# Weaving the recurrence of a gated linear layer between the linear products of its projections, on one Trainium2 core

## The chip, the core and the metric

The kernel runs on one core of a Trainium2 chip. The metric is the device time of one execution in microseconds (us), as the median over runs. TensorE multiplies matrices into PSUM banks, VectorE (DVE) and ScalarE (ACT) work on what lies in PSUM and SBUF, GpSimd (POOL) and SyncE (SP) issue transfers here. Each engine has an instruction queue of its own and runs it in the order written; engines wait for each other on semaphores.

## The reference, cut to what matters

The model has two layers; only the first layer's mixer, a gated linear recurrence with eight heads, is touched. For 1152 frames (1024 of a prompt, 8 sequences of 16 of running streams) it computes:

```
proj = h @ w_in                       # h: 1152 x 1024; q, f, i, g: 1024 columns each
fg = lb + (1 - lb) * sigmoid(f);  q = silu(q);  k = 1 - fg;  logf = log(fg);  v = i
# per head (key width 128, value width 128), block by block:
A = einsum('bhtk,bhsk,bhtsk->bhts', qb, kb, decay)
o = einsum('bhts,bhsv->bhtv', A, vb) + einsum('bhtk,bhkv->bhtv', qb * exp(G), S)
S_new = exp(G_last) * S + einsum('bhsk,bhsv->bhkv', kb * exp(G_last - G), vb)
o = rms_norm(o, norm_g) * silu(g)
x = x + o @ w_out
```

## The kernel before

The first phase is `hgrn_phase`. Everything lies with features on partitions and the 1152 frames in three groups of 384 columns (`G = 3`, `GT = 384`), one PSUM bank of 512 words for each: `lin[0..2]`. Five more banks, `rb[0..4]`, serve the recurrence.

A weight matrix comes as slabs of 1024 by 128. A slab is split by ScalarE into a rounded part (`split_hi`, line 196) and by VectorE into the remainder (`split_lo`, line 200), and stands in one of two buffers. A linear product (`Slabs.product`, lines 206 to 208) is three matmuls of 384 columns: high by high, high by low, low by high. A projection of a head takes 24 such products: three groups by eight blocks of the contraction.

The phase is a row of ten bodies, `body(h, par0)`, written out for 0, 1, 8 and 9 and run by a loop over pairs for 2 to 7. Body h does four things on TensorE. (1) For head r = h - 1: nine turns of `k_end` (line 628), the chunk products (line 635: 64 products of 16 columns, each two matmuls in the trace, masked by VectorE at line 506; line 637 for the running streams), the state updates (lines 656 and 660), the outputs (lines 674 to 685) and the sums of squares (lines 696 to 698). (2) For head h - 2: the output projection with its 24 products, each of which VectorE adds to `x` (line 522). (3) For head h: the projections f, v, q and g, in this order of slabs. (4) For head h: nine turns of the values (line 703).

The order on TensorE is written out by hand: turns of `k_end`, all chunk products, 24 products of the output projection, all state updates, projection f, all outputs, projection v, sums of squares, turns of the values, projections q and g. A product n of the output projection waits until VectorE has added product n - 3 (`dve_evac`), since there are three `lin` banks.

VectorE's body begins with the mask of the chunk products (lines 506, 507) and the values spread by stream (line 510); then `split_lo` of slab f, the 24 additions to `x`, the chain of 15 states (line 529), the streams' states (line 536), `split_lo` of slab v, and then the gate work of head h. ScalarE's body begins with the copies of the turned `k_end` (line 413), which wait until VectorE has finished the gate of the last head (line 605); then it splits slab f, whose buffer is free when projection g of the last body is done.

Of the kernel before, what the change touches and what calls it, by code (L numbers as in the profile page):

```python
# [18 lines left out]
ALU = mybir.AluOpType  # L19
# [7 lines left out]
P = 128  # L27
EPS = 1e-6
D = 1024
KB = D // P  # L30
T_PROMPT = 1024
DEC_B = 8
# [193 lines left out]
def hgrn_phase(nc, env, x):  # L226
# [38 lines left out]
    with ExitStack() as ctx:  # L265
# [19 lines left out]

        def k_at(i):
            return NC * SB * i * (i + 1) // 2
# [109 lines left out]
        def _(act):  # L397
# [8 lines left out]

            def body(h, par0):
# [9 lines left out]
                if has(h, 0, 8):  # L417
                    if body_slabs(h):
                        hi(h, par0, 0)
                    hi(h, par0, 1)  # L420
                    base = units_before(h) + (24 if body_slabs(h) else 0)
                    for g in range(G):
                        hold(act, W.units, base + g + 1, tk)
                        act.activation(tmp1[:, g * GT:(g + 1) * GT], lin[g][:, 0:GT], ACT.Exp, scale=-1.0).then_inc(act_evac, 1)
                    hold(act, f_dve, h * 4 + 1, tk)
                    act.activation(tmp1[:, :], tmp2[:, :], ACT.Ln).then_inc(f_act, 1)
                    hi(h, par0, 2)
                    hold(act, f_dve, h * 4 + 2, tk)
                    act.activation(e_end[:, 0:NC], decay[:, CH - 1:T_PROMPT:CH], ACT.Exp)
                    act.activation(e_end[:, NC:NCH], decay[:, T_PROMPT + DEC_T - 1:T:DEC_T], ACT.Exp)  # L430
# [5 lines left out]
                if has(h, 0, 8):  # L436
                    for g in range(G):
                        hold(act, W.units, base + 3 + g + 1, tk)
                        act.activation(turn_rows[:, g * GT:(g + 1) * GT], lin[g][:, 0:GT], ACT.Copy).then_inc(v_rows_set, 1)
                    for g in range(G):  # L440
                        hold(act, v_turned, h * 3 + g + 1, tk)
                        act.activation(vals[:, 3 * g:3 * g + 3, :], lin[g][:, 0:GT], ACT.Copy).then_inc(act_evac, 1)
# [34 lines left out]
        def _(dve):  # L477
# [19 lines left out]
            def body(h, par0):  # L497
                r = h - 1
                if has(h, 1, 9):
# [12 lines left out]
                if has(h, 0, 8) and body_slabs(h):  # L512
                    lo(h, par0, 0)
                if isinstance(h, int) and h == 8:
                    W.split_lo(dve, 39, 1, 1)
                if has(h, 2, 10):
                    dve.drain()
                    for nb in range(KB):
                        for g in range(G):
                            hold(dve, W.units, units_before(h) + nb * G + g + 1, tk)  # L520
                            xs = x[:, nb, g * GT:(g + 1) * GT]
                            dve.tensor_tensor(xs, xs, lin[g][:, 0:GT], ALU.add).then_inc(dve_evac, 1)
# [16 lines left out]
                if has(h, 0, 8):  # L539
                    lo(h, par0, 1)  # L540

# [69 lines left out]
        def _(pe):  # L611
# [5 lines left out]

            def body(h, par0):
                r = h - 1
                has_out = body_slabs(h)  # L620
                first = units_before(h)
                if has(h, 1, 9):
                    hold(pe, f_dve, r * 4 + 4, tk)
                    hold(pe, q_dve, r * 2 + 2, tk)
# [5 lines left out]
                    for c in range(NC):  # L630
                        rows, col = c % 2 * CH, c // 2 * CH
                        for i_ in range(NS):
                            n = SB * (i_ + 1)
                            at = k_at(i_) + c * n
                            pe.matmul(rb[3][rows:rows + n, col + i_ * SB:col + (i_ + 1) * SB], k_mid[:, at:at + n],
                                      q_mid[:, c * CH + i_ * SB:c * CH + (i_ + 1) * SB], start=True, stop=True)
                    pe.matmul(rb[4][:, 0:P], k_mids[:, :], q_mid[:, T_PROMPT:T], start=True, stop=True).then_inc(att_done, 1)
# [13 lines left out]
                if has(h, 1, 9):  # L651
                    hold(pe, turned_out, r + 1, tk)
                    hold(pe, att_masked, r + 1, tk)
                    for c in range(NC):
                        rows = slice(c % 2 * CH, (c % 2 + 1) * CH)
                        i = pe.matmul(ds_at(c), k_endT[rows, c // 2, :], vals[rows, c // 2, :],
                                      start=True, stop=True)
                    i.then_inc(ds_done, 1)
                    hold(pe, v_spread, r + 1, tk)
                    pe.matmul(rb[4][:, :], k_endT[:, NT - 1, :], v_own[:, 0:4, :].rearrange("p b v -> p (b v)"),  # L660
                              start=True, stop=True).then_inc(ds_done, 1)
                if has(h, 0, 8):
                    hold(pe, W.lo_done, slab_no(h, 0) + 1, tk)
                    for g in range(G):
                        if isinstance(h, int) and h == 0:
                            N.wait_group(pe, g)
                        elif isinstance(h, int) and h == 1:
                            pe.wait_ge(act_evac, 12 - 2 + g)
                        else:
                            hold(pe, dve_evac, (h - 1) * 24 - 2 + g, tk)  # L670
                        W.block(pe, lin[g][:, 0:GT], pars(par0, h, 0), h_hi, h_lo, g).then_inc(W.units, 1)
                if has(h, 1, 9):
                    hold(pe, chained, r * 2 + 1, tk)
                    pe.matmul(rb[0][:, :], k_endT[:, NT - 1, :], v_own[:, 4:8, :].rearrange("p b v -> p (b v)"),
                              start=True, stop=True).then_inc(ds_done, 1)
                    for c in range(NC):
                        rows = slice(c % 2 * CH, (c % 2 + 1) * CH)
                        out = rb[1 + c % 2][:, c // 2 * CH:(c // 2 + 1) * CH]
                        pe.matmul(out, vals[rows, c // 2, :], attT[rows, c // 2 * CH:(c // 2 + 1) * CH], start=True, stop=c == 0)
                        if c:  # L680
                            pe.matmul(out, states[:, c - 1, :], q_dec[:, c * CH:(c + 1) * CH], start=False, stop=True)
                    pe.matmul(rb[3][:, 0:P], vals[:, NT - 1, :], attTs[:, :], start=True, stop=False)
                    hold(pe, s_in, (r + 1) * 16, tk)
                    for b in range(DEC_B):
                        i = pe.matmul(rb[3][:, b * DEC_T:(b + 1) * DEC_T], s_old[:, b, :],
                                      q_dec[:, T_PROMPT + b * DEC_T:T_PROMPT + (b + 1) * DEC_T], start=False, stop=b == DEC_B - 1)
                    i.then_inc(o_done, 1)
                if has(h, 0, 8):
                    hold(pe, W.lo_done, slab_no(h, 1) + 1, tk)
                    for g in range(G):  # L690
                        hold(pe, act_evac, h * 12 + g + 1, tk)
                        W.block(pe, lin[g][:, 0:GT], pars(par0, h, 1), h_hi, h_lo, g).then_inc(W.units, 1)
# [6 lines left out]
                if has(h, 0, 8):  # L699
                    for g in range(G):  # L700
                        hold(pe, v_rows_set, h * 3 + g + 1, tk)
                        for tile in range(3):
                            i = pe.transpose(lin[g][:, tile * P:(tile + 1) * P], k_endT[:, 3 * g + tile, :], ident[:, :])
                        i.then_inc(v_turned, 1)
                for k in (2, 3):
                    if has(h, 0, 8):
                        hold(pe, W.lo_done, slab_no(h, k) + 1, tk)
                        for g in range(G):
                            hold(pe, act_evac, h * 12 + 3 * (k - 1) + g + 1, tk)
                            W.block(pe, lin[g][:, 0:GT], pars(par0, h, k), h_hi, h_lo, g).then_inc(W.units, 1)  # L710
# [1599 lines left out]
```

## Time and profile before

| what | value |
|---|---|
| median of 3 runs | 4170.64 us (4170.51 to 4170.9) |
| profiled execution | 4176.33 us, span 4174.8 us |
| TensorE busy | 3778.9 us, 91% of the span |
| VectorE busy | 2151.0 us, 52% |
| ScalarE busy | 1085.9 us, 26% |
| mean granted clock of TensorE | 0.885 |

The span is the time from the first instruction to the last; the profiled execution's own time holds 1.5 us more around it. The granted clock is the share of TensorE's full speed; at each moment it is one of two levels, 1.0 (2.4 GHz) or 0.5 (1.2 GHz). A matmul's row gives its start and how long it was in the pipe; matmuls overlap, so what one costs is the distance to the next start, or a stretch divided by its count.

### The profile page before, as it was taken

What the parts mean: (1) busy time and instruction counts of PE and PEld (TensorE: products, weight loads), DVE (VectorE), ACT (ScalarE), POOL (GpSimd) and SP (SyncE); (2) the same over time, 40 slices, a digit from 0 to 9 for tenths busy, and PEclk for the clock granted to TensorE, in tenths of its full rate; (3) what the DMA queues carried; (4) which work ended last, traced back from release to release, by engine and by line L of the source; (5) the groups of instructions that cost most, each with busy time, mean ns of one, the idle gap of its engine ahead of it and who ended that gap; (6) DMA issues with size and microseconds to landing.
All of it is one profiled execution on the core that took longest, in us unless ns stands there. A gap on an engine that the chain in (4) does not pass through costs nothing. (4 is left out here: it accounts for less than half of the span.)

```text
span 4174.8 us, 55581 instructions
## 1 busy us (share of the span) xinstructions
PE 3778.9 (91%) x19897; PEld 3308.1 (79%) x19897; DVE 2151.0 (52%) x3823; ACT 1085.9 (26%) x1841; POOL 220.7 (5%) x300
## 2 busy tenths in 40 slices
PE   6999999997999999998978678787889799999998
PEld 5988898876999999988964235453448699999997
DVE  5455555545445444455458757775323434444445
ACT  4322222323111111122123234342331311112111
POOL 2000000003000000011000000000000300000000
PEclk8888888888999999999976766666999999999999
DMA  2111111101111111111211100001331111111111
GB/s 82 36 35 34 37 37 37 37 11 33 41 41 46 36 48 39 44 42 53 83 66 41 51 11 11 1 1 58 151 121 41 33 41 41 46 41 46 41 41 58
DMA packets 58107, 187.19 MB, mean 45 GB/s; under 512 B 6984, under 2 KB 23376, under 8 KB 53520
## 3 DMA queue, kind: packets, MB, share of 16 engines
q1 hardware_dynamic: 53216, 165.23, 11.8%
q0 software_dynamic: 4656, 18.65, 1.4%
q8 instruction: 170, 2.79, 0.3%
q14 instruction: 65, 0.53, 0.0%
HBM read 164.28 MB, written 19.57 MB: 44 GB/s over the span
## 5 line engine op out<-in xcount | busy, mean ns | idle before, releaser
L206 PE MATMUL ff0lin<-ff0h_hi,ff0w_hi 128*128 128x384 f32 x1056 | 356.2, 337 | 22.7 <-POOL ff0h_lo L164 14.2
L206 PE MATMUL ff1lin<-ff1h_hi,ff1w_hi 128*128 128x384 f32 x1056 | 356.2, 337 | 22.3 <-POOL ff1h_lo L164 14.4
L207 PE MATMUL ff0lin<-ff0h_lo,ff0w_hi 128*128 128x384 f32 x1056 | 355.4, 337 | 0.0
L208 PE MATMUL ff0lin<-ff0h_hi,ff0w_lo 128*128 128x384 f32 x1056 | 355.2, 336 | 0.0
L207 PE MATMUL ff1lin<-ff1h_lo,ff1w_hi 128*128 128x384 f32 x1056 | 355.1, 336 | 0.0
L208 PE MATMUL ff1lin<-ff1h_hi,ff1w_lo 128*128 128x384 f32 x1056 | 355.0, 336 | 0.0
L206 PE MATMUL hg_lin<-hg_h_hi,hg_w_hi 128*128 128x384 f32 x768 | 270.4, 352 | 16.4 <-POOL hg_h_lo L164 14.5
L207 PE MATMUL hg_lin<-hg_h_lo,hg_w_hi 128*128 128x384 f32 x768 | 264.4, 344 | 0.0
L208 PE MATMUL hg_lin<-hg_h_hi,hg_w_lo 128*128 128x384 f32 x768 | 264.1, 344 | 0.0
L206 PEld LDWEIGHTS ff0lin<-ff0h_hi,ff0w_hi 128*128 128x128 f32 x1056 | 200.3, 190 | 25.1 <-POOL ff0h_lo L164 14.8
L206 PEld LDWEIGHTS ff1lin<-ff1h_hi,ff1w_hi 128*128 128x128 f32 x1056 | 200.2, 190 | 24.8 <-POOL ff1h_lo L164 15.0
L1688 PE MATMUL ap_bank<-c_ident,ap_probs 128*128 128x128 f32 x576 | 130.5, 374 | 92.4 <-ACT ap_probs_t L1746 70.8
L1688 PEld LDWEIGHTS ap_bank<-c_ident,ap_probs 128*128 128x128 f32 x576 | 89.3, 188 | 142.4 <-ACT ap_probs L1755 86.1
L207 PEld LDWEIGHTS ff0lin<-ff0h_lo,ff0w_hi 128*128 128x128 f32 x1056 | 200.3, 190 | 0.0
L208 PEld LDWEIGHTS ff0lin<-ff0h_hi,ff0w_lo 128*128 128x128 f32 x1056 | 200.3, 190 | 0.0
L207 PEld LDWEIGHTS ff1lin<-ff1h_lo,ff1w_hi 128*128 128x128 f32 x1056 | 200.2, 190 | 0.0
L208 PEld LDWEIGHTS ff1lin<-ff1h_hi,ff1w_lo 128*128 128x128 f32 x1056 | 200.0, 189 | 0.0
L974 DVE TENSOR_TENSOR x<-x,ff1lin 128x384 f32<-128x384 f32 x264 | 141.1, 552 | 102.3 <-PE ff1lin L208 99.9
L974 DVE TENSOR_TENSOR x<-x,ff0lin 128x384 f32<-128x384 f32 x264 | 141.1, 552 | 101.8 <-PE ff0lin L208 99.4
L206 PE MATMUL ff1lin<-ff1y_hi,ff1w_hi 128*128 128x384 f32 x528 | 180.1, 341 | 2.5 <-DVE ff1w_lo L200 2.5
L206 PE MATMUL ff0lin<-ff0y_hi,ff0w_hi 128*128 128x384 f32 x528 | 180.1, 341 | 2.5 <-DVE ff0w_lo L200 2.5
L207 PE MATMUL ff1lin<-ff1y_lo,ff1w_hi 128*128 128x384 f32 x528 | 180.1, 341 | 0.0
(347 smaller groups left out, 8275.4 us busy)
## 6 DMA issues: line engine op xcount, KB each, us to landing
ff0raw<-in_weights SPq DMA_DIRECT2D x66, 512.0 KB, 3.5
ff1raw<-in_weights SPq DMA_DIRECT2D x66, 512.0 KB, 3.6
hg_raw<-in_weights SPq DMA_DIRECT2D x40, 512.0 KB, 3.6
as_keys<-in_cache_k SPq DMA_DIRECT2D x16, 1024.0 KB, 4.9
as_vals<-in_cache_v SPq DMA_DIRECT2D x8, 2048.0 KB, 9.2
pj_raw<-in_weights SPq DMA_DIRECT2D x18, 512.0 KB, 4.2
se_keys<-in_cache_ki SPq DMA_DIRECT2D x8, 1024.0 KB, 4.9
x<-in_x SPq DMA_DIRECT2D x3, 1536.0 KB, 9.8
```

Of the source, the lines that this page charges most:

```text
L206: pe.matmul(out, w_hi, x_hi, start=start, stop=False)
L207: pe.matmul(out, w_hi, x_lo, start=False, stop=False)
L208: return pe.matmul(out, w_lo, x_hi, start=False, stop=stop)
L974: dve.tensor_tensor(xs, xs, lin[n % 6][:, 0:GT], ALU.add).then_inc(down_out, 1)
L1688: i = pe.transpose(tr[c // 4][:, c % 4 * P:(c % 4 + 1) * P], probs[:, half, c * P:(c + 1) * P], const["ident"][:, :])
```

## The change

The order of the work changes; the work and its instructions stay the same.

- TensorE: the 65 chunk products are spread over the 24 products of the output projection (two or three after each). The 16 state updates and the streams' update come one after each of the products 1 to 17 of projection f (products are numbered from 0). The outputs (26 parts) come one or two after each of the products 1 to 15 of projection v. The turns of the values come at three places: within projection v, after it, and within projection q. The sums of squares stand after the first group of q.
- The updates that overwrite the bank of the chunk products (`UPDATE_LATE`, chunks 9, 11, 13 and 15) come last among the updates, and only they wait for the mask.
- The wait for the decayed queries (`q_dve`) moves behind the first product of the output projection.
- VectorE: the mask and the spread values go behind the 24 additions to `x`; `split_lo` of slab v comes before the chain of states.
- ScalarE: the copies of the values' rows and turned values are interleaved to match; the two exponentials of the chunk ends (`e_end`) go behind them.

```
+        ATT_PARTS = NC * NS + 1
+        UPDATE_LATE = [c for c in range(NC // 2, NC) if c % 2]
+        UPDATE_ORDER = [c for c in range(NC) if c not in UPDATE_LATE] + UPDATE_LATE
+        UPDATE_PARTS = NC + 1
+        OUTPUT_PARTS = 1 + NC + 1 + DEC_B
+        LAST_OUTPUT = 15
...
                     hi(h, par0, 2)
-                    hold(act, f_dve, h * 4 + 2, tk)
-                    act.activation(e_end[:, 0:NC], decay[:, CH - 1:T_PROMPT:CH], ACT.Exp)
-                    act.activation(e_end[:, NC:NCH], decay[:, T_PROMPT + DEC_T - 1:T:DEC_T], ACT.Exp)
+                    v_rows(h, base, 0)
...
+                    v_tokens(h, 0)
+                    v_rows(h, base, 1)
+                    v_rows(h, base, 2)
+                    v_tokens(h, 1)
+                    v_tokens(h, 2)
+                    hold(act, f_dve, h * 4 + 2, tk)
+                    act.activation(e_end[:, 0:NC], decay[:, CH - 1:T_PROMPT:CH], ACT.Exp)
+                    act.activation(e_end[:, NC:NCH], decay[:, T_PROMPT + DEC_T - 1:T:DEC_T], ACT.Exp)
...
+            def update_part(r, n):
+
+                if n == 0:
+                    hold(pe, turned_out, r + 1, tk)
+                if n == UPDATE_PARTS - 1:
+                    hold(pe, v_spread, r + 1, tk)
+                    pe.matmul(rb[4][:, :], k_endT[:, NT - 1, :], v_own[:, 0:4, :].rearrange("p b v -> p (b v)"),
+                              start=True, stop=True).then_inc(ds_done, 1)
+                    return
+                c = UPDATE_ORDER[n]
+                if c == UPDATE_LATE[0]:
+                    hold(pe, att_masked, r + 1, tk)
+                rows = slice(c % 2 * CH, (c % 2 + 1) * CH)
+                i = pe.matmul(ds_at(c), k_endT[rows, c // 2, :], vals[rows, c // 2, :], start=True, stop=True)
+                if n == NC - 1:
+                    i.then_inc(ds_done, 1)
...
                             W.product(pe, lin[g][:, 0:GT], par0, nb * P, o_hi[:, g * GT:(g + 1) * GT],
                                       o_lo[:, g * GT:(g + 1) * GT], True, True).then_inc(W.units, 1)
...
+                            if has(h, 1, 9):
+                                if n == 0:
+                                    hold(pe, q_dve, r * 2 + 2, tk)
+                                for part in range(ATT_PARTS * n // 24, ATT_PARTS * (n + 1) // 24):
+                                    att_part(r, part)
...
+                        linear(h, par0, 0, kb, g)
+                        if has(h, 1, 9) and 1 <= n <= UPDATE_PARTS:
+                            update_part(r, n - 1)
...
+                        linear(h, par0, 1, kb, g)
+                        if has(h, 1, 9) and 1 <= n <= LAST_OUTPUT:
+                            for part in range(OUTPUT_PARTS * (n - 1) // LAST_OUTPUT, OUTPUT_PARTS * n // LAST_OUTPUT):
+                                output_part(r, part)
+                        if n == 2 * KB + 3:
+                            turn_v(h, 0)
+                    turn_v(h, 1)
```

`att_part`, `output_part` and `turn_v` hold the matmuls of the old lines 635 to 637, 674 to 685 and 703, unchanged; `linear` is one product of a projection.

## Rows read from the trace of the kernel before

**Rows 1.** The page: TensorE's busy time, and its granted clock in 40 slices.

```profile
PE 3778.9 (91%) x19897; PEld 3308.1 (79%) x19897; DVE 2151.0 (52%) x3823; ACT 1085.9 (26%) x1841; POOL 220.7 (5%) x300
...
PEclk8888888888999999999976766666999999999999
```

**Rows 2.** Windows of TensorE over one body: stretch, length, busy (matmuls), granted clock, DMA share, GB/s.

```profile
546.40:576.10 29.70, 26.82 (x212) 0.83 0.06 19
576.10:591.50 15.40, 15.40 (x107) 1.00 0.02 5
591.50:625.30 33.80, 33.80 (x156) 0.75 0.20 63
625.30:653.90 28.60, 28.35 (x161) 1.00 0.11 38
```

**Rows 3.** Windows of TensorE: chunk products twice, outputs twice, products alone.

```profile
547.40:553.00 5.60, 5.60 (x89) 1.00 0.01 3
553.10:556.90 3.80, 3.80 (x42) 0.50 0.00 0
...
591.50:597.30 5.80, 5.80 (x33) 1.00 0.07 28
597.50:611.30 13.80, 13.80 (x52) 0.50 0.19 60
...
628.50:653.90 25.40, 25.23 (x144) 1.00 0.13 43
```

**Rows 4.** Timeline of VectorE and ScalarE at the start of that body: start, length, idle before.

```profile
547.63 1.36 DVE L605 SCALAR_TENSOR_TENSOR hg_gate<-hg_k_endT,hg_gate 128x1152 f32<-128x1152 f32 x1 [4.56 <-ACT hg_k_endT L472]
...
560.97 1.22 DVE L200 TENSOR_TENSOR hg_w_lo<-hg_raw,hg_w_hi 128x1024 fp32r<-128x1024 f32 x1
562.48 1.48 DVE L522 TENSOR_TENSOR x<-x,hg_lin 128x384 f32<-128x384 f32 x3 [0.28 <-issue]
...
549.11 1.25 ACT L413 ACTIVATE hg_k_endT<-hg_rec 128x512 f32<-128x512 f32 x3 [1.62 <-DVE hg_gate L605]
550.24 1.07 ACT L196 ACTIVATE hg_w_hi<-hg_raw 128x1024 fp32r<-128x1024 f32 x1
```

**Rows 5.** Timeline of TensorE in that body.

```profile
546.33 1.14 PE L628 MATMUL hg_rec<-c_ident,hg_k_end 128*128 128x128 f32 x9
...
563.18 0.58 PE L206 MATMUL hg_lin<-hg_o_hi,hg_w_hi 128*128 128x384 f32 x1 [2.88 <-DVE x L522]
...
576.12 2.06 PE L656 MATMUL hg_rec<-hg_v,hg_k_endT 64*128 64x128 f32 x32
578.11 1.13 PE L660 MATMUL hg_rec<-hg_v_own,hg_k_endT 128*128 128x512 f32 x2
...
591.57 1.02 PE L674 MATMUL hg_rec<-hg_v_own,hg_k_endT 128*128 128x512 f32 x2
...
608.04 3.43 PE L685 MATMUL hg_rec<-hg_q_dec,hg_s_old 128*128 128x16 f32 x16
...
627.06 0.39 PE L698 MATMUL hg_rec<-hg_o_work,c_ones_v 128*128 128x128 f32 x2
627.28 1.15 PE L703 MATMUL hg_lin<-c_ident,hg_k_endT 128*128 128x128 f32 x9
```

**Rows 6.** Windows: next output projection; attention, with its costliest group, grouped by line.

```profile
667.20:670.30 3.10, 3.10 (x11) 0.50 0.00 0
...
673.00:675.90 2.90, 2.90 (x9) 0.50 0.56 184
676.00:679.00 3.00, 3.00 (x18) 1.00 0.00 0
...
2814.00:2831.00 17.00, 17.00 (x52) 0.50 0.01 1
...
L1688 PE MATMUL ap_bank<-c_ident,ap_probs 128*128 128x128 f32 x32 | 7.9, 426 | 0.0
```

**Rows 7.** Timeline of VectorE: the chain of states.

```profile
578.72 6.26 DVE L529 SCALAR_TENSOR_TENSOR hg_states<-hg_states,hg_e_end,hg_rec 128x128 f32<-128x128 f32 x15
```

More of the change, by code:

```diff
@@ L498, in body @@
                 r = h - 1
+                if has(h, 0, 8) and body_slabs(h):
+                    lo(h, par0, 0)
+                if isinstance(h, int) and h == 8:
+                    W.split_lo(dve, 39, 1, 1)
+                if has(h, 2, 10):
+                    dve.drain()
+                    for nb in range(KB):
+                        for g in range(G):
+                            hold(dve, W.units, units_before(h) + nb * G + g + 1, tk)
+                            xs = x[:, nb, g * GT:(g + 1) * GT]
+                            dve.tensor_tensor(xs, xs, lin[g][:, 0:GT], ALU.add).then_inc(dve_evac, 1)
                 if has(h, 1, 9):
@@ L511, in body @@
                                       spread(own_b[:, :].unsqueeze(2), [P, DEC_B, P]), ALU.mult).then_inc(v_spread, 1)
[L512 to L522, printed above, removed]
+                if has(h, 0, 8):
+                    lo(h, par0, 1)
                 if has(h, 1, 9):
@@ L650, in body @@
                                       o_lo[:, g * GT:(g + 1) * GT], True, True).then_inc(W.units, 1)
[L651 to L661, printed above, removed]
+                            if has(h, 1, 9):
+                                if n == 0:
+                                    hold(pe, q_dve, r * 2 + 2, tk)
+                                for part in range(ATT_PARTS * n // 24, ATT_PARTS * (n + 1) // 24):
+                                    att_part(r, part)
+                elif has(h, 1, 9):
+                    hold(pe, q_dve, r * 2 + 2, tk)
+                    for part in range(ATT_PARTS):
+                        att_part(r, part)
@@ L672, in body @@
[L672 to L687, printed above, removed]
@@ new lines, in body @@
+                    for n in range(G * KB):
+                        g, kb = divmod(n, KB)
+                        if kb == 0:
+                            if isinstance(h, int) and h == 0:
+                                N.wait_group(pe, g)
+                            elif isinstance(h, int) and h == 1:
+                                pe.wait_ge(act_evac, 12 - 2 + g)
+                            else:
+                                hold(pe, dve_evac, (h - 1) * 24 - 2 + g, tk)
+                        linear(h, par0, 0, kb, g)
+                        if has(h, 1, 9) and 1 <= n <= UPDATE_PARTS:
+                            update_part(r, n - 1)
+                else:
+                    if has(h, 1, 9):
+                        for part in range(UPDATE_PARTS):
+                            update_part(r, part)
@@ new lines, in body @@
+                    turn_v(h, 1)
+                else:
+                    if has(h, 1, 9):
+                        for part in range(OUTPUT_PARTS):
+                            output_part(r, part)
+                if has(h, 0, 8):
+                    hold(pe, W.lo_done, slab_no(h, 2) + 1, tk)
+                    hold(pe, act_evac, h * 12 + 3 + 1, tk)
+                    for kb in range(KB):
+                        linear(h, par0, 2, kb, 0)
+                        if kb == KB // 2:
+                            turn_v(h, 2)
```

95 lines of the change are left out of this document (57 added, 38 removed).

## The prediction

> **What bounds the kernel now.** I read the page first. TensorE is busy for 91% of the span, and its granted clock, 0.8 in the first slices, is 0.9 to 1.0 where the feed-forward layer runs [rows 1]. So in the changed phase the question is less whether TensorE works than how long each piece takes and at which clock. The windows come second. Between the end of one projection g and the next, one body lasts 29.7 + 15.4 + 33.8 + 28.6 = 107.5 us, and TensorE is busy in 104.4 of them [rows 2]. The reader should see where the clock is not 1.00: in the first stretch (turns, chunk products, output projection) it is 0.83, in the third (outputs, projection v) 0.75.
>
> The finer windows say why. Alone, 144 matmuls of products take 25.2 us at full clock, 0.175 each, 0.525 for a product of three; at half clock nine take 2.9, 0.97 for a product [rows 3, 6]. Chunk products take 5.6/89 = 0.063 us each at full clock and 3.8/42 = 0.090 at half; about 5.6 us after they begin the clock falls. In the outputs it falls about 5.8 us after their start and stays at 0.50 through 13.8 us [rows 3]. In this phase each fall comes after a stretch of small matmuls or a wait, each return after a run of wide products: in the next body the run from 667.2 to 670.3 is cut by a wait and the clock is still at half after it; the run of 2.9 us from 673.0 is followed by full clock [rows 6].
>
> The one real wait is 2.88 us before product 3 of the output projection, for VectorE's first addition [rows 5]. After it the clock was at half again.
>
> **The change, part by part.** Per body, with T the start of the `k_end` turns (546.33). No instruction is added or removed, no transfer is issued elsewhere in its queue (the weight loads on SP follow `lo_done`, the state transfers on POOL follow `chained` and `o_done`, and neither holds TensorE).
>
> *Output projection with chunk products.* Who releases product 3 now? VectorE no longer has the mask (until then it stood before the additions), but `split_lo` of slab f is still there. It needs ScalarE's `split_hi`, which stands behind the `k_end` copies, and these wait for the gate: the gate ends at T + 2.7, the copies at T + 4.0, `split_hi` at T + 5.0 [rows 4]. Then 0.1 + 1.22 + 0.3 + 0.5 for `split_lo`, the pause and the first addition [rows 4] give T + 7.1. TensorE arrives at about T + 4.4: 1.1 for turns, then three products with their eight parts. So a wait of some 2.7 us stays. What is late is no longer VectorE's mask but ScalarE's copy. The wait comes earlier than before and stands amid small matmuls, so I take the clock to fall as it did around the wait of 2.88.
>
> Then 21 products follow, each with 5.4 chunk matmuls on average. At half clock that is 0.97 + 5.4 x 0.09 = 1.46 us; at full clock 0.525 + 0.34 = 0.87. Each group also changes the array's shape twice. A bound: two matmuls of 128 columns cost 0.22 us (627.06 to 627.28), 0.11 each [rows 5], while outputs, which change between operands of 64 and 128 rows after every second one, cost about 0.18 with half the columns [rows 3]; that is some 0.15 per change. With none the slot is 1.46, with two at full price 1.76; I take 1.6, nearer to none as the chunk matmuls already change widths among themselves. Does the clock come back? The nearest rows are on both sides: an unbroken 2.9 us of products, after which it returned, and 17 us of attention in which 20 wide matmuls alternate with 32 turns of 128 columns: TensorE is busy throughout and stays at 0.50 [rows 6]. In the weave no unbroken run is longer than 0.97 us, so I take the second. Cost: 7.1 + 21 x 1.6 = 40.7 against 29.7: **+11.0** (bounds: -2 at full clock, +14 at 1.76).
>
> The additions to `x` were covered before too and are now further from the bound (0.5 us each against a slot of 1.6). The mask and the spread values now lie beside projection f: only the late updates wait for it, eight us on. It costs nothing.
>
> *Projection f with updates.* In a row the 32 update matmuls take 2.0 us, 0.125 per update [rows 5]; neighbours use different halves of the rows and run side by side. Alone between products, an update is 2 x 0.11 and two changes, 0.52; with free changes 0.22. I take 0.45, as 64-row operands are what the bound was read from: 24 x 0.525 + 16 x 0.45 + 0.95 for the streams' update = 20.7. The half clock that comes in from the weave adds 1 us if the last streams' product and the first two products of f (some 2.4 us nearly unbroken) bring it back, 11 if only the streams' update at product 17 does; I take 3.5. 24.2 against 15.4: **+8.8** (bounds +2 and +17).
>
> The Trainium skill ("TensorE: Matmul & The Clock Gate", Part 3, on what overlaps) says that a weight load overlaps matmuls in flight only where the row group differs. The 0.062 per update matmul against 0.11 agrees, and by that rule the weave gives this overlap away.
>
> *Projection v with outputs.* At full clock: v 12.6, streams' update 0.95, 62 matmuls at 0.18 = 11.2, 16 of the streams' at 0.11 and two more = 2.0, one turn 0.36: 27.1. A wait may stand before the first: the chain of states takes 6.26 us and a copy of 0.3 before it [rows 7] and TensorE needs 5.7 (0.95 and nine products). 0.9, only at full clock. At full clock this would save 5.8 of 33.8. But outputs still fill 1.26 of each 1.79 us slot (1.73 parts of four matmuls), and outputs made the clock fall before. I take it to fall about 6 us in. From there a slot costs 1.35 more (0.45 for the product, 6.9 x 0.13 for the outputs, since (13.8 - 3.3)/34 = 0.31 at half clock [rows 3, 5]): 5.6 slots 7.5, the streams' slots 3, the way back 1. 27.1 + 11.4 = 38.5: **+4.7** (bounds -6 and +9).
>
> *The rest.* Turns, sums and projections q and g stay at full clock. `e_end` and later values copies push ScalarE's chain towards g's first group: 1 us of wait at most 3, less the gaps in the old stretch: **+0.3**.
>
> **The sum.** 11.0 + 8.8 + 4.7 + 0.3 = 24.8 us per body. The first weave is in bodies 2 to 8, the others in 1 to 7: seven times each. 174 us on the profiled 4176.3 gives 4350; the median stands 5.7 below, so **4344**.
>
> **The rivals.**
>
> *The clock holds (faster).* If the return after the wait comes within 3 us although small matmuls lie between, every later stretch is at full clock. With cheap changes: 27.8, 18.0, 27.9 and +0.3 against 29.7, 15.4, 33.8: -4.9 per body, -34, **4137**. For it: with a wide product every 0.9 us the weave is denser than anything that made the clock fall, the wait aside. Against it: the attention row. It decides if at half clock the first weave comes back at all. The Trainium skill's table of advice on the same page ("Why this matters for your kernels") lays a fallen clock to idle gaps between bursts; by that rule it would come back and this rival would hold. The chunk stretch, busy yet falling at 553 [rows 3], speaks against it.
>
> *Clock held, changes dear (no difference).* Slots of 1.07 and updates of 0.5: 31.0, 21.5, 27.9: +1.8, less what the shorter wait gives: within 8 us of no change, **4175**.
>
> *Only one stretch loses the clock.* Outputs hold (v at 27.1, f back at once, 21.7): +11.0 + 6.3 - 6.7 + 0.3 = 10.9 per body, +76, **4247**.
>
> **How the numbers follow.** The forecast has 0.52, with a range of its own of 4290 to 4410 (slots of 1.5 to 1.76, f back at once or late); one stretch alone 0.2; no difference 0.06; faster 0.2; slower than 4410 0.02. Over 0.2% (8 us) is what a measurement here can tell. The range 4155 to 4410 leaves out most of the faster case and the last. Faster 0.2, same 0.06, slower 0.74.
>
> **What would show it.** The granted clock of the output projection's stretch: near 0.5 from the wait to its end (right), near 1.0 from 3 us after it (wrong, by up to 14 us a body). The wait before product 3 in that stretch, some 2.7 us, released by VectorE's addition: were it under 1 us, the whole first term falls. The start distance from update to product: 0.45 beyond 0.525. The clock in projection v: falling some 6 us in. Most of the sum hangs on a fallen clock not coming back in a mixed stream; if that is wrong, the sign is.

## The result, and the profile after

The changed kernel takes 4359.45 us (4328.78 to 4389.38, 4 runs) against 4170.77 us of the kernel before: a ratio of 1.0447, interval 1.0411 to 1.0483. It is slower, 15 us above the predicted 4344 and inside the forecast's range of 4290 to 4410. The profiled execution took 4353.76 us, 177.4 more than that of before.

The page of the changed kernel: span, busy times and TensorE's granted clock in 40 slices.

```profile
span 4352.2 us, 55578 instructions
PE 3947.7 (91%) x19897; PEld 3352.4 (77%) x19897; DVE 2153.4 (49%) x3823; ACT 1085.7 (25%) x1841; POOL 220.7 (5%) x300
...
PEclk8857878777799999999996756666899999999999
```

The counts of instructions are those of [rows 1]; TensorE is busy 168.8 us longer for the same 19897 matmuls. Its first slices read 8 8 5 7 8 7 8 7 7 7 7 where they read 8 before. So nearly all of the 177.4 us is not idle time but slower work, and the slices place it in the changed phase.

Windows of TensorE, columns as in [rows 2]: first one body (T = 636.3) cut as there, with the first stretch cut again where the wait ends; then three stretches of the body before it, and of the one after it.

```profile
636.30:643.40 7.10, 4.22 (x35) 0.89 0.00 0
643.50:682.10 38.60, 38.49 (x177) 0.50 0.04 14
682.20:707.20 25.00, 25.00 (x108) 0.92 0.07 22
707.30:736.00 28.70, 27.52 (x160) 1.00 0.17 58
736.10:765.70 29.60, 27.74 (x156) 1.00 0.12 37
...
497.70:541.80 44.10, 41.95 (x212) 0.59 0.04 14
541.90:580.30 38.40, 38.40 (x109) 0.54 0.05 14
580.40:607.90 27.50, 27.50 (x162) 1.00 0.18 60
...
765.80:810.30 44.50, 42.72 (x210) 0.57 0.04 13
810.40:834.60 24.20, 24.20 (x108) 0.96 0.07 22
834.70:870.80 36.10, 34.92 (x160) 0.76 0.13 46
```

The second line is the result in one row: 38.6 us, busy throughout, clock 0.50. In the other bodies the first stretch is much the same, and the later ones come in two kinds. Projection f with the updates takes 24.2 us where the clock is back soon and 38.4 where it isn't; projection v with the outputs 27.5 or 36.1. Taken over all seven bodies that have a stretch (the first is in bodies 2 to 8, the others in 1 to 7; the lengths are read from the trace in the same way):

| stretch | before, [rows 2] | predicted | after, mean of seven | after, each body |
|---|---|---|---|---|
| turns, chunk products, output projection | 29.7 | 40.7 | 45.4 | 45.7, 45.9, 44.1, 45.9, 44.5, 45.9, 45.8 |
| projection f, updates | 15.4 | 24.2 | 28.7 | 24.3, 38.5, 24.8, 38.5, 25.1, 24.3, 25.0 |
| projection v, outputs | 33.8 | 38.5 | 32.3 | 39.2, 35.0, 30.4, 27.6, 28.8, 36.2, 28.8 |
| the rest | 28.6 | 28.9 | 28.7 | 28.3 to 29.8 |

The means minus [rows 2] are +15.7, +13.3, -1.5 and +0.1: 27.6 per body where 24.8 was predicted, 193 us in seven. The body of [rows 2] was a short one of before (its six full bodies took 107.3 to 110.5, mean 109.4). Against the means of before over the same seven bodies (30.2, 15.8, 34.8 and 28.6) the differences are +15.2, +12.8, -2.5 and +0.1, some 179 us in seven, and the whole grew by 177.

Timeline of TensorE in that body: start, length, form; in brackets the idle time before and what ended it. First the wait and the chunk weave, then projection f with an update.

```profile
643.61 0.66 PE L206 MATMUL hg_lin<-hg_o_hi,hg_w_hi 128*128 128x384 f32 x1 [3.09 <-DVE x L524]
...
646.37 0.72 PE L641 MATMUL hg_rec<-hg_q_mid,hg_k_mid 128*48 128x16 f32 x6
647.02 0.69 PE L206 MATMUL hg_lin<-hg_o_hi,hg_w_hi 128*128 128x384 f32 x1
...
648.28 0.78 PE L641 MATMUL hg_rec<-hg_q_mid,hg_k_mid 128*32 128x16 f32 x6
648.99 0.69 PE L206 MATMUL hg_lin<-hg_o_hi,hg_w_hi 128*128 128x384 f32 x1
...
690.14 0.45 PE L206 MATMUL hg_lin<-hg_h_hi,hg_w_hi 128*128 128x384 f32 x1
...
690.87 0.48 PE L657 MATMUL hg_rec<-hg_v,hg_k_endT 64*128 64x128 f32 x2
691.28 0.44 PE L206 MATMUL hg_lin<-hg_h_hi,hg_w_hi 128*128 128x384 f32 x1
```

Three readings. The wait before product 3 is still there, 3.09 us, and VectorE's addition ends it. From 647.02 to 648.99 is one slot (a product and the small matmuls behind it) with six chunk matmuls at half clock: 1.97, the longest kind; with the slots that have four the mean is 38.6/21 = 1.84. From 690.14 to 691.28 is a product with one update at full clock: 1.14, so an update costs 1.14 - 0.525 = 0.62.

The longest waits of TensorE in the changed phase: instruction that waited, what released it, us in total, times, longest.

```profile
PE hg_lin L206 <- DVE x L524: 18.7, 7, 3.1
PE hg_rec L665 <- DVE hg_states L546: 10.4, 6, 4.7
```

And VectorE and ScalarE ahead of that wait:

```profile
641.40 1.23 DVE L200 TENSOR_TENSOR hg_w_lo<-hg_raw,hg_w_hi 128x1024 fp32r<-128x1024 f32 x1 [2.46 <-ACT hg_w_hi L196]
642.91 1.48 DVE L524 TENSOR_TENSOR x<-x,hg_lin 128x384 f32<-128x384 f32 x3 [0.28 <-issue]
```

```profile
639.05 1.25 ACT L428 ACTIVATE hg_k_endT<-hg_rec 128x512 f32<-128x512 f32 x3 [1.62 <-DVE hg_gate L620]
640.18 1.07 ACT L196 ACTIVATE hg_w_hi<-hg_raw 128x1024 fp32r<-128x1024 f32 x1
```

VectorE stood idle for 2.46 us until ScalarE had split the slab, and ScalarE came to it only after the `k_end` copies. The first addition starts at T + 6.6 and ends at T + 7.2. The mask, which stood in VectorE's way before, is gone from it, and nothing was won: a second chain is just as long. In seven bodies the waits come to 18.7 us.

Where in the body does the clock fall? The wait stands from T + 4.2 to between T + 6.0 and T + 7.3. In five of the seven bodies the clock fell within it, 0.7 to 1.6 us after it began; in body 8 it fell as the wait ended and in body 4 at T + 7.7, 1.2 us behind it. The kernel before has no wait there, and its clock fell at T + 3.9 to T + 6.8, 2.8 to 5.7 us after the first chunk product; the 5.6 us of [rows 3] was one of its latest. So these two kernels do not show the wait to be what drops the clock.

### The profile page after: what moved, and what is told of

Same layout as the page of the kernel before. It is cut to its first block and busy times, and to the rows that moved or that the text cites. A ratio compares the mean times of both kernels' runs of the same rounds, so it can differ in the third digit from the quotient of the medians.

```text
span 4352.2 us, 55578 instructions
## 1 busy us (share of the span) xinstructions
PE 3947.7 (91%) x19897; PEld 3352.4 (77%) x19897; DVE 2153.4 (49%) x3823; ACT 1085.7 (25%) x1841; POOL 220.7 (5%) x300
## 5 line engine op out<-in xcount | busy, mean ns | idle before, releaser
L206 PE MATMUL ff1lin<-ff1h_hi,ff1w_hi 128*128 128x384 f32 x1056 | 355.7, 337 | 24.2 <-POOL ff1h_lo L164 15.6
L206 PE MATMUL hg_lin<-hg_h_hi,hg_w_hi 128*128 128x384 f32 x768 | 309.3, 403 | 23.1 <-POOL hg_h_lo L164 14.7
L207 PE MATMUL hg_lin<-hg_h_lo,hg_w_hi 128*128 128x384 f32 x768 | 273.9, 357 | 0.0
L208 PE MATMUL hg_lin<-hg_h_hi,hg_w_lo 128*128 128x384 f32 x768 | 273.7, 356 | 0.0
L206 PEld LDWEIGHTS ff1lin<-ff1h_hi,ff1w_hi 128*128 128x128 f32 x1056 | 200.0, 189 | 26.7 <-POOL ff1h_lo L164 16.2
L524 DVE TENSOR_TENSOR x<-x,hg_lin 128x384 f32<-128x384 f32 x192 | 104.5, 553 | 185.9 <-PE hg_lin L208 183.9
L206 PEld LDWEIGHTS hg_lin<-hg_h_hi,hg_w_hi 128*128 128x128 f32 x768 | 156.4, 204 | 47.8 <-issue 19.5
```

The costliest lines, as they stand in the source:

```text
L206: pe.matmul(out, w_hi, x_hi, start=start, stop=False)
L207: pe.matmul(out, w_hi, x_lo, start=False, stop=False)
L208: return pe.matmul(out, w_lo, x_hi, start=False, stop=stop)
```

## The experiments

Two theories stood at the start. By the clock theory, most of the loss is a fallen clock that does not come back in the mixed stream; by the shape theory, it is the price of changing the array's shape (the rows and columns of the weights, 128*128 for a product, fewer for most small matmuls) again and again, whatever the clock. "Before" is the same kernel in all; all other kernels are told by what they change in the changed one.

### The chunk products in a row again

```
                     i.then_inc(turned, 1)
+                    hold(pe, q_dve, r * 2 + 2, tk)
+                    for part in range(ATT_PARTS):
+                        att_part(r, part)
...
-                                for part in range(ATT_PARTS * n // 24, ATT_PARTS * (n + 1) // 24):
-                                    att_part(r, part)
```

> The changed kernel with the chunk products back in one row ahead of the output projection; updates and outputs stay woven. Clock theory (a wait amid small matmuls drops the clock, the mixed stream does not get it back): the stretch from the turns of k_end to projection f, 45.3 us with the weave, falls to about 26 (1.1 turns, 10.3 chunk products, 24 products at VectorE's rate of 0.55 with the first few at half clock), and the wait before product 3 is gone, since TensorE now comes there later than VectorE's first addition. Seven times -19 is about -135 us: 4225. Shape theory (the weave costs what the changes of operand shape cost, at any clock): the same direction here, since the changes go too, so this run does not tell the two apart; it sizes the first weave.

Measured: 4201.56 us (4194.49 to 4206.56), ratio to before 1.0077 [1.006, 1.0094]. One edit takes away 158 us of the 189. Windows of this kernel, one body:

```profile
556.20:582.50 26.30, 26.30 (x213) 0.81 0.07 21
582.50:605.80 23.30, 23.30 (x108) 1.00 0.08 24
605.80:634.60 28.80, 27.64 (x162) 1.00 0.17 57
```

The first stretch is 26.3, 3.4 below [rows 2]: the wait is gone (0.15 at most), because the row occupies TensorE while ScalarE and VectorE come round. The clock fell all the same, 3.8 to 6.1 us into each of bodies 2 to 8, for 10 to 14 us, and came back in the products. So the new order of VectorE does pay, but only with the row kept. Projection f starts at full clock and takes 23.3, which is the price of the updates alone: 7.9 above [rows 2]; only body 1 began it at half clock, and took 39.2. Projection v took from 28.8 to 38.0 (mean 32.1).

### The slab split before the copies

```
                 r = h - 1
+                if has(h, 0, 8) and body_slabs(h):
+                    hi(h, par0, 0)
                 if has(h, 1, 9):
...
-                    if body_slabs(h):
-                        hi(h, par0, 0)
                     hi(h, par0, 1)
```

> The changed kernel, all three weaves kept, with ScalarE splitting slab f ahead of its copies of the turned k_end instead of behind them. VectorE's first addition then ends at about T + 4.7 instead of T + 7.1, so the wait before product 3 shrinks from about 3 us to 0.3. Clock theory: the clock holds through the first weave, a slot falls from 1.82 us to about 1.1 and the stretch from 45.3 to about 28; seven times -17 is -120 us: 4240. Shape theory: the slot stays at about 1.8, only the wait goes: seven times -2.7, 4340.

Measured: 4274.79 us (4261.81 to 4285.19), ratio 1.024 [1.0212, 1.0269]; between the two numbers, and the bodies say why. In three of seven the wait shrank to 0.35 to 0.54 us and the clock held; in two it was 1.2 and the clock was lost; in body 8, which has no slab to split and waits 2.68, it was lost; and in body 7 it was lost with a wait of 0.54. Windows of the first stretch: body 5, body 4, body 7.

```profile
582.50:610.80 28.30, 27.76 (x213) 1.00 0.07 20
...
450.80:493.50 42.70, 41.52 (x211) 0.58 0.04 14
818.40:861.50 43.10, 42.56 (x212) 0.56 0.04 13
```

The same instructions take 28.3 at full clock and 43.1 at half. That is the clock, 15 us of it. How far the wait decides it is less clear: the clock held in three of the four bodies with the small wait and fell in all three with more, and in body 7 it fell at T + 4.9, only 0.65 us after the wait began. But 28.3 is still 2.0 more than the row of the first experiment, which runs part of its way at half clock. Timeline in body 5 at full clock:

```profile
591.48 0.44 PE L206 MATMUL hg_lin<-hg_o_hi,hg_w_hi 128*128 128x384 f32 x1
...
592.20 0.52 PE L641 MATMUL hg_rec<-hg_q_mid,hg_k_mid 128*48 128x16 f32 x6
592.65 0.44 PE L206 MATMUL hg_lin<-hg_o_hi,hg_w_hi 128*128 128x384 f32 x1
...
593.84 0.44 PE L206 MATMUL hg_lin<-hg_o_hi,hg_w_hi 128*128 128x384 f32 x1
```

A product with six chunk matmuls takes 1.17 to 1.19. By the rows of before it is 0.525 + 6 x 0.063 = 0.90; the weave adds 0.27. This is no fixed price: with four chunk matmuls a slot mostly takes 0.90 to 0.93 against 0.78, 0.12 to 0.15 more, and with eight (in the sixth experiment) 1.24 against 1.03, 0.21 more. Neither theory alone is enough.

What the extra time is can be read in the changed kernel. The streams' outputs there have small matmuls too, in the same number format as the chunk products and the updates, but with full 128*128 weights, and they cost nothing extra: 727.59 to 728.34 is 0.75, which is 0.525 for the product and 0.11 for each of the two small ones. So neither the format nor the small number of columns is what costs.

```profile
727.59 0.42 PE L206 MATMUL hg_lin<-hg_h_hi,hg_w_hi 128*128 128x384 f32 x1
...
728.20 0.29 PE L679 MATMUL hg_rec<-hg_q_dec,hg_s_old 128*128 128x16 f32 x2
728.34 0.42 PE L206 MATMUL hg_lin<-hg_h_hi,hg_w_hi 128*128 128x384 f32 x1
```

The weight loads around an update (body 5 of the changed kernel, as in the timeline above):

```profile
690.43 0.19 PEld L208 LDWEIGHTS hg_lin<-hg_h_hi,hg_w_lo 128*128 128x128 f32 x1
690.87 0.29 PEld L657 LDWEIGHTS hg_rec<-hg_v,hg_k_endT 64*128 64x128 f32 x2 [0.25 <-issue]
```

Within a product a weight load starts together with the matmul before its own (the load at 690.43, its matmul at 690.60). At the change to the update, the load starts only with its own matmul, at 690.87, 0.26 us after the start of the matmul before; at the change back it is 0.20 us after. All 28 changes around updates at full clock in this projection f read so. Before the streams' small matmuls with 128*128 weights the load runs ahead as inside a product (727.06, for the matmul at 727.23). What the weave pays for is thus a weight load that no longer runs ahead.

### Outputs alone woven

The chunk products as in the first experiment, and the updates in one row, after product 7 of projection f. They also go in the order of the chunks, so that all from chunk 9 on stand behind the wait for the mask; that holds for every version below but the sixth:

```
-                        if has(h, 1, 9) and 1 <= n <= UPDATE_PARTS:
-                            update_part(r, n - 1)
+                        if has(h, 1, 9) and n == 7:
+                            for part in range(UPDATE_PARTS):
+                                update_part(r, part)
```

> Chunk products in one row ahead of the output projection, updates in one row after product 7 of projection f, only the outputs woven with projection v. Both theories: first stretch 26 (as in the run with the chunks in a row), f 12.6 + 3.0 = 15.6, v 28.8 where the clock holds and 35 where it falls in the outputs. Sum with q and g (28.4): 99 to 105 us a body against 107.5 to 110 before. If the clock holds in v in most bodies, seven times -7 gives about 4125; if it falls in all, 4165. A time above 4171 would say that a new wait stands somewhere.

Measured: 4114.89 us (4111.05 to 4118.34), ratio 0.9863 [0.9847, 0.988], a little below the expected span. Windows, one body:

```profile
509.40:535.70 26.30, 26.30 (x212) 0.81 0.07 21
535.70:551.30 15.60, 15.60 (x108) 1.00 0.13 39
551.30:580.30 29.00, 29.00 (x160) 0.94 0.17 55
```

In a row the updates are back at 15.6 for the stretch in bodies 2 to 7. In projection v the clock was low for 17 us in two of seven bodies, for 3.4 in four (as in the last line) and not at all in one; the mean length is 30.5 against 33.8 in [rows 2].

### Updates in pairs

```
-                        if has(h, 1, 9) and 1 <= n <= UPDATE_PARTS:
-                            update_part(r, n - 1)
+                        if has(h, 1, 9) and 1 <= n <= NC // 2 + 1:
+                            for part in range(2 * n - 2, min(2 * n, UPDATE_PARTS)):
+                                update_part(r, part)
```

The two chunks of a pair take different halves of the rows; the chunk weave stays as it is, the updates go in the order of the chunks.

> The changed kernel with the updates woven two at a time, an even chunk and the odd one beside it, after products 1 to 8 of projection f, the streams' update after 9. Shape theory: neighbours use different halves of the rows and run side by side again, and half of the changes of shape go; at full clock projection f falls from 24.5 us to about 20. Clock theory adds nothing for f at full clock (the same stretch length), only that with less small work between products the clock may come back sooner in f: 4359 - 25 to 60 = 4300 to 4335. If f stays at 24.5 at full clock, a single update's price is not made of overlap and changes.

Measured: 4296.43 us (4288.08 to 4301.82), ratio 1.0304 [1.0287, 1.0322], 63 us below the changed kernel. Timeline in projection f:

```profile
644.57 0.49 PE L657 MATMUL hg_rec<-hg_v,hg_k_endT 64*128 64x128 f32 x4
644.99 0.44 PE L206 MATMUL hg_lin<-hg_h_hi,hg_w_hi 128*128 128x384 f32 x1
...
645.71 0.49 PE L657 MATMUL hg_rec<-hg_v,hg_k_endT 64*128 64x128 f32 x4
646.13 0.45 PE L206 MATMUL hg_lin<-hg_h_hi,hg_w_hi 128*128 128x384 f32 x1
```

The distance from product to product is 1.14 again, now with four matmuls between: two updates for the price of one. This is the sharpest result on shapes. The stretch takes 19.0 to 20.3 in bodies 2 to 7 (26.7 in body 1); the first stretch stays at 45.2 on average, so pairing does nothing there.

### No weave at all

The third experiment with the outputs in one row between projections f and v, as before the change; what is left is the new order of VectorE and ScalarE and the updates' place.

```
+                if has(h, 1, 8):
+                    for part in range(OUTPUT_PARTS):
+                        output_part(r, part)
...
-                        if has(h, 1, 9) and 1 <= n <= LAST_OUTPUT:
-                            for part in range(OUTPUT_PARTS * (n - 1) // LAST_OUTPUT, OUTPUT_PARTS * n // LAST_OUTPUT):
-                                output_part(r, part)
```

> No weave at all: chunk products, updates (after product 7 of projection f) and outputs each in one row, with the changed order on VectorE (additions to x before the mask) and ScalarE. It parts the gain of the version that weaves only the outputs (4114.9) into its two halves. The wait of 2.6 to 2.9 us before product 3 is gone (first stretch 26.8 as measured with the row); the outputs cost what they did before, 19.7 us with the clock falling about 6 us in. If the reordering of VectorE is the whole gain: about 4115. If the outputs' weave gives back what the trace shows (v with outputs 30.4 on average against 33.8): seven times -2.9 from the wait alone, 4150.

Measured: 4150.63 us (4148.49 to 4151.72), ratio 0.9945 [0.9932, 0.9959]. Of the gain in the third experiment, 20 us come with the new order and the updates' place, 36 with the woven outputs. The first stretch is 26.5 on average where it was 30.2 before, 26 us in seven, of which the waits of before were 18.4.

### An unbroken run behind the wait

No chunk part after products 3 to 6; their parts are spread over the later ones.

```
+        ATT_CUTS = [ATT_PARTS * n // 24 for n in range(4)] + [8] * 4 + [8 + (ATT_PARTS - 8) * n // 17 for n in range(1, 18)]
...
-                                for part in range(ATT_PARTS * n // 24, ATT_PARTS * (n + 1) // 24):
+                                for part in range(ATT_CUTS[n], ATT_CUTS[n + 1]):
```

> The changed kernel with the chunk products kept out from behind products 3 to 6 of the output projection, so that five products follow the wait in one run; the 57 parts left come three or four after each of products 7 to 23. Nothing else changes, the wait stays. Clock theory (a mixed stream does not bring the clock back, an unbroken run does): full clock from about 4 us after the wait in most bodies, the 17 later slots at about 1.3 us, stretch to projection f 7.1 + 3.9 + 22 = 33 against 45.3, seven times -12, about 4275; where the denser parts drop the clock again, less. Rival (in this stretch the clock does not come back whatever the order, as long as small matmuls follow within it): 44 to 46 us, time unchanged at 4330 to 4390.

Measured: 4223.15 us (4214.65 to 4256.0), ratio 1.0113 [1.0095, 1.0131]: 136 below the changed kernel and below the 4275 expected. Windows in one body; the wait ends in the first, the second holds the run, the third the rest of the output projection, the fourth projection f.

```profile
582.90:590.00 7.10, 4.24 (x35) 0.91 0.00 0
590.00:595.50 5.50, 5.29 (x19) 0.50 0.32 95
595.60:614.90 19.30, 19.30 (x158) 1.00 0.01 2
614.90:638.20 23.30, 23.30 (x108) 1.00 0.08 24
```

The wait is as long as ever (18.6 us in seven, longest 3.1), nothing was taken out, and even more parts stand in each later slot. Yet the clock comes back after 5.5 us and stays through 19.3 us of the same mixture in which it stayed at 0.50 for 38.6. The stretch falls from 45.4 to 31.4 on average, in the slowest of the four runs. In exchange projection v went wrong more often, 35.9 on average; why, these runs don't say.

### Outputs spread thinner and thicker

The third experiment with `LAST_OUTPUT` at 19 and at 12 instead of 15.

> The version that weaves only the outputs (4114.9), with the 26 output parts spread over products 1 to 19 of projection v instead of 1 to 15: 1.4 parts after a product instead of 1.7. Clock theory: less small work between products, so the clock falls in fewer bodies (it fell in two of seven to 34.8 us, otherwise 27.4 to 29); v with outputs 27.4 to 29 in all; but o_done comes four products later, so ScalarE's and VectorE's chain to projection g is late by about 2 us a body. Net between -10 and +10: 4105 to 4125, and q and g at 30 us against 28.5. Rival (the falls come by the phase of the clock's changes alone): falls as often as before, 4130.

> The same with the parts over products 1 to 12: 2.2 parts after a product. Clock theory: the clock falls in every body as it does in a row of outputs, v with outputs 35 or more, seven times +5: 4150. Rival: falls as often as with 15 (two of seven) and o_done three products earlier: 4105 to 4115.

Measured, 19: 4100.83 us (4097.81 to 4103.93), ratio 0.9825 [0.9812, 0.9839]. Measured, 12: 4165.53 us (4158.91 to 4176.7), ratio 0.9983 [0.9974, 0.9992]. Window of projection v with the outputs, first with 19, then with 12:

```profile
542.50:570.60 28.10, 28.10 (x161) 1.00 0.13 41
```

```profile
576.30:611.70 35.40, 35.40 (x160) 0.76 0.14 45
```

The same 26 parts among the same products: 1.4 parts a product, and the clock held in seven of seven bodies; 1.7 (the third experiment), and it was low for 17 us in two of seven; 2.2, and it was low for 17 us and more in all seven. Projections q and g took 28.7 in each. A difference of 65 us hangs on one constant. Against the outputs in a row (the fifth experiment) the thin weave is worth 50 us.

### Chunk products in two rows, and in three

From the version with 19: the chunk products no longer in one row ahead of the output projection, but 32 parts ahead and 33 after product 9; then 32 ahead, 16 after product 7 and 17 after product 14.

```
-                    for part in range(ATT_PARTS):
+                    for part in range(ATT_ROWS[0][1] if has_out else ATT_PARTS):
                         att_part(r, part)
...
+                                for (_, a), (at, b) in zip(ATT_ROWS, ATT_ROWS[1:]):
+                                    for part in range(a, b if at == n else a):
+                                        att_part(r, part)
```

> The best version so far (outputs woven over products 1 to 19, updates in one row; 4100.8) with the chunk products in two rows of 32 and 33 parts, 4.1 us each at full clock: ahead of the output projection and after product 9 of it. In one row of 8.4 us the clock fell in every body, 10.2 us at half in the stretch of 26.5. Clock theory: a row of 4.1 us lies below the 5.6 us after which the clock fell, so it holds in both in most bodies; stretch 26.5 - 5 + 0.4 (two more changes of shape) = 22, seven times -4.5, about 4070. Where the first row comes right ahead of a wait again (the first addition at T + 7.1, TensorE there at about T + 6.9) it may fall all the same and come back in the nine products: -0 to -2 a body. Rival (each row drops the clock once, so two rows cost twice): 14 us at half, 4110 to 4125.

> The same with three rows: 32 parts ahead, 16 after product 7, 17 after product 14. Clock theory: as with two rows or 0.3 us a body more for the changes, 4070 to 4075; if the second row of two drops the clock for its length, this one is the faster. Rival (each row drops the clock once): 4120 or more.

Measured, two: 4094.56 us (4090.97 to 4099.22), ratio 0.9812 [0.9799, 0.9826]. Measured, three: 4088.47 us (4086.33 to 4092.69), ratio 0.9796 [0.9782, 0.9809]. First stretch, two rows in two bodies, then three rows:

```profile
494.40:521.50 27.10, 27.10 (x213) 0.81 0.07 21
693.30:716.60 23.30, 23.01 (x214) 1.00 0.08 24
```

```profile
492.90:516.20 23.30, 23.01 (x212) 1.00 0.08 24
```

At full clock the stretch takes 23.3 in either. With two rows of some 4 us the clock still fell in six of seven bodies (mean 25.9), with a first row of 4 and two of 2 us it held in two and was low for 3.4 in most others (mean 24.2). The expected 4070 was missed: it leaned on the 5.6 us of [rows 3], and in other bodies of before the clock fell 2.8 to 2.9 us after the first chunk product. The version with three rows beats both kernels, by 2.0% and by 6%.

## Why the prediction came right, point by point

**What the weaves are worth, one by one.** The experiments form a ladder from before to after: 4170.6 (before), 4150.6 (order of VectorE, no weave), 4114.9 (outputs woven), 4201.6 (updates too), 4359.5 (chunk products too). That is -20, -36, +87 and +158. (The second was timed beside another set of runs of before, 4172.4; the others beside 4170.2 to 4170.8.) The change holds two gains, 56 us together, and two losses, 245 together.

**The output projection, +11.0 forecast, +15.7 measured.** The wait was right in size, place and cause: T + 7.1 forecast for the first addition's end and 7.2 measured, 2.7 forecast and 1.7 to 3.1 measured. That the clock falls around it and does not come back in the mixed stream was right in all seven bodies. The sixth experiment shows the second half: with four products left free of chunk matmuls the clock returned, the wait being as it was. That the wait is what drops it is not shown: in the second experiment the clock held in three bodies where the wait was small, but it fell in a fourth like them, and in the first it fell with no wait over 0.15 us. Mis-sized was the slot, 1.6 at half clock against 1.84. I had taken the changes of shape nearer to free than to full; they are dearer than full. A slot with six chunk matmuls and its product takes 1.81 to 1.97 at half clock, mostly 1.86: 0.96 + 6 x 0.090 leaves 0.31 to 0.47 for two changes, against 0.30 at my upper bound.

**Projection f, +8.8 forecast, +13.3 measured.** Two terms were small. An update alone costs 0.62 and not 0.45, above my upper bound of 0.52: 16 x 0.17 = 2.7. I had built that bound from two matmuls and two changes at 0.15; the changes are some 0.2 each. And the half clock that comes in was put at 3.5 on average; against the 23.3 of the first experiment it is 1 to 2 in five bodies and 15 in two, 5.3 on average. Both ways back that I named occur: the early one in five bodies, and in two the late one, 1.5 us after the start of the streams' update and 35.3 us into a stretch of 38.5.

The Trainium skill's rule on overlap ("TensorE: Matmul & The Clock Gate", Part 3), by which a weight load hides behind matmuls in flight only where the row group differs, agrees with the fourth experiment: four matmuls on alternating halves cost what two on one half do, 1.14 with the product. Its "only" does not hold here: the matmuls of a product all use the same 128 rows and start every 0.175 us, though each has a weight load of 0.19.

**Projection v, +4.7 forecast, -1.5 measured.** Here the step "I take it to fall about 6 us in" was wrong as a statement on every body. The clock fell for 17 us and more in three of seven and for 3.4 us in one; the other three took 27.6 to 28.8, where 27.1 plus the wait of 0.9 had been worked out. The term was a toss of a coin and not one value for every body. The seventh and eighth experiments show where this is so: with 15 as the last product it goes either way, with 19 the clock held in every body, with 12 it fell in every body. The rival in which the outputs hold had this right for about half of the bodies.

**The rest, +0.3 forecast, +0.1 measured.** The new wait that I priced does exist (5.7 us in seven, 0.8 at most, ended by ScalarE) and costs what the gaps gave back.

**The sum.** +4.7, +4.5, -6.2 and -0.2 per body against forecast: the errors cancel in part, which is luck. Of the 2.8 that stay, 20 us in seven, some 14 go again because the body of [rows 2] was shorter than the mean of before. So the profiled run came to 4353.8 where 4350 was worked out for it, which looks better than the terms are. The median is further off, 4359 against 4344, since I took it to lie 5.7 us below the profiled run, as it did before, and it lies 5.7 above.

**The rivals.** That the clock holds, with cheap changes, fails on both counts: it is lost in the first stretch, and the second experiment shows that where it holds, the stretch takes 28.3 with a wait of 0.54, where I had priced 27.8 with one of 2.7. The second rival, with dear changes, was nearer on the price of a slot and wrong on the clock; its 31.0 does not follow from its own slots, which give 7.1 + 21 x 1.07 = 29.6, and with that it would forecast some 4174, still no difference. The Trainium skill's advice on the same page ("Why this matters for your kernels"), which lays a fallen clock to idle gaps, agrees with the falls around the waits of 1.7 to 3.1 us and does not cover the rest: the first experiment lost the clock with no wait over 0.15 us in the stretch, and the second window of the body above has 38.49 of 38.60 us busy, at 0.50. The measurement decides.

**Open.** In the second experiment the clock held in body 5 and fell in body 7 with the same wait of 0.54 us, so what drops it in the first stretch, the wait or the small matmuls around it, was not separated; no run has the weave with no wait at all. In the sixth, projection v lost it more often than in the changed kernel. And why a slot with six chunk matmuls pays more than one with four or eight was not followed.

## What to carry to other kernels

Weaving small matmuls between large ones hides nothing when TensorE is already busy throughout. It adds two changes of shape per slot, here 0.12 to 0.4 us at full clock where the weights' shapes differ, and it takes away the unbroken run of wide products by which a fallen clock came back. It pays only where it keeps a clock that the row loses and has few changes to add: the outputs, whose row stood at half clock for 17 us and more and changes shape within itself, gained 36 to 50 us when woven thinly; at 2.2 parts a product they took 15 us more than in the row (4165.5 against 4150.6). Break up other rows of small matmuls into a few short rows and leave whole runs of wide products between them; where pieces must be woven, put partners on different row halves side by side, since they cost one. And when an engine's wait is to be cured by moving its work, price the second longest chain to the same wait first: here it was as long as the one removed.

## What the hardware showed that I had not expected

- The clock makes a busy stream's time uncertain. The kernel before spreads over 4170.5 to 4175.7 us in its four runs here (4167.9 to 4181.7 in the runs beside the experiments), the changed one over 4328.8 to 4389.4. Its four times follow the mean granted clock of the run: 4328.8 at 0.874, 4353.8 at 0.868, 4365.1 at 0.864 and 4389.4 at 0.860. The three versions with 19 as the last product with outputs spread over 6 to 8 us.
- A mixture of products and chunk matmuls ran 38.6 us at 0.50 in one kernel, and a somewhat denser one 19.3 us at 1.00 in another; what the second had more was a run of five products without small ones at its start.
- At full clock, two changes of shape cost 0.12 to 0.27 us around chunk matmuls and about 0.4 around 64-row ones (updates: 0.62 less 2 x 0.11), nothing around small matmuls with 128*128 weights, and an update on the other row half added beside the first costs nothing.
- Cutting the chunk products into two rows left the clock falling in six of seven bodies, cutting the second row again left 3.4 us at half in four, 6.8 in one and none in two.
